# Two hybrid blocks in one kernel: the attention without its matmuls on a block of zeros

## The chip, the cores and the metric

The kernel runs on one core of one Trainium2 chip, as one program in one launch. The metric is the device time of that launch in microseconds (us), as the median of several runs; less is better. TensorE (PE) multiplies, VectorE (DVE) and ScalarE (ACT) work element by element, GpSimd (POOL) and SyncE (SP) do the rest and issue transfers. Each engine works through its own list of instructions in order; semaphores tie the lists together.

## The reference

Two blocks of two layers each follow one another on x of 1 x 256 tokens x 1024 features, all in fp32. The first block (a convolution mixer, a recurrent mixer and a mixture of experts) is not touched. The second block has feed-forward parts around a mixer with three kinds of attention:

```python
for l in range(DEPTH):            # DEPTH = 2
    h = h + 0.5 * swiglu(rms_norm(h, ffn1_norm[l]), ...)
    h = h + hybrid_mixer(rms_norm(h, mix_norm[l]), ...)
    h = h + 0.5 * swiglu(rms_norm(h, ffn2_norm[l]), ...)

def hybrid_mixer(u, ...):
    proj = u @ w_in
    o_a = dsa_attention(aq, ak, av, iq, ik, iw)      # 4 heads, the 64 best keys of a query
    o_b = moba_attention(bq, bk, bv)                 # 4 heads, causal (one block of 256 keys)
    o_c = forgetting_attention(cq, ck, cv, log_f)    # 8 heads, causal, with a decay
    o_c = o_c * jax.nn.sigmoid(cg)
    return jnp.concatenate([o_a, o_b, o_c], axis=-1) @ w_out
```

Each attention is softmax(scores) times v, for heads of 64 features.

## The kernel before, in words

Every large product is done in three matmuls on a high and a low part of both operands. Weights arrive through a ring of buffers ("raw"), ScalarE makes the high part (L670), VectorE the rest (L1053). In the second block TensorE runs `ffn` (L2073 to L2075 up, L1796 to L1800 down), then `mixer`, then `ffn` again, in each of two layers.

Within `mixer` the attention is done in eight **units** in a fixed order (`UNITS`, L76): a unit is one block of 128 queries (b = 0 or 1, so 128 or 256 keys) and one group of four heads. The order is b=0 groups 1, 2, 3, then b=1 groups 1, 2, 3, and last the two units of group 0, whose mask needs the choice of the best keys. They are numbered 0 to 7 here. Per unit u:

- `scores(u)` on TensorE: L2164 (q times k, a contraction over 64 rows), L2169 (decay) and L2173 or L2175 (mask) into two banks of `W`. It is written two units ahead: scores(u+2) stands behind the transposes of unit u.
- `maxima(u)` on VectorE, L1641: the row maxima, `amax`.
- `exponentials(u)` on ScalarE, L1007: `Sb`, with the sums.
- the transposes of `Sb` on TensorE, L2191, into banks 0 and 1 of `acc`.
- ScalarE copies them to `PT`, L1018. In ScalarE's list this copy stands behind exponentials(u+1).
- TensorE multiplies `PT` with v, L2201, 64 columns at a time, into bank 2 or 3 of `acc` ("the product with v" below).
- `finish(u)` on VectorE, L1623 to L1633, divides by the sums into `attn`.

In the same stretch VectorE picks the best keys (`best_keys` L1606 and L1608, `chosen_bias` L1614 and L1616) in four portions, in the iterations of units 0 to 3, each ahead of maxima(u+2). Iterations 4 to 7 have none.

Behind the units TensorE transposes `attn` (L1702), ScalarE and VectorE make its two parts (L676, L1068), and the out-projection begins (L1796).

TensorE's list for unit u is: a wait for finish(u-2), `keep_warm(4, u)`, a wait for exponentials(u), the transposes, scores(u+2), a wait for the copy, the product with v. `keep_warm` (L2143 to L2147) runs four matmuls of 256 columns, of a 128x128 block `zeros` against `xT_hi`, into the bank of `acc` that the product with v of this unit then overwrites. Nothing reads what they write. `zeros` is set once, at the start, by VectorE (L1140).

Of the kernel before, what the change touches and what calls it, by code (L numbers as in the profile page):

```python
# [8 lines left out]
F32 = mybir.dt.float32  # L9
F32R = mybir.dt.float32r  # L10
I32 = mybir.dt.int32

P = 128
SEQ = 256
# [131 lines left out]
def build_program(nc, A, out):  # L146
    ctx = ExitStack()
    with ctx:
# [3 lines left out]
        def at(name, shape, dt=F32):  # L152

            cols = 1
            for s in shape[1:]:
                cols *= s
            t = nc.alloc_sbuf_tensor_at(name, shape, dt, offset=place[0])
            place[0] += (cols * 4 + 31) // 32 * 32
            assert place[0] <= nc.sbuf_usable_end, name
            return t  # L160
# [11 lines left out]
        xT_hi = at("xT_hi", [P, KC, SEQ], F32R)  # L172
# [11 lines left out]
        wr = at("wr", [P, KC, NE])  # L184
        wr_hi = at("wr_hi", [P, KC, NE], F32R)
        wr_lo = at("wr_lo", [P, KC, NE], F32R)
        zeros = at("zeros", [P, P], F32R)
        lneps = at("lneps", [P, 1])
        rmeps = at("rmeps", [P, 1])
        onec = at("onec", [P, 1])  # L190
# [131 lines left out]
        acc = ctx.enter_context(nc.psum_tensor("acc", [P, 4, 512], F32))  # L322
# [336 lines left out]
        def _(act):  # L659
# [69 lines left out]
            for i, names in enumerate(VEC_SETS):  # L729
                n = sum(r for _, r in names)  # L730
                c0 = VEC_AT[names[0][0]]
                act.wait_ge(vec_ps, 1)
                last = s.activation(vecs[:, c0:c0 + n], acc[:, 1 + i, 0:n], ACT.Copy)
# [313 lines left out]
        def _(dve):  # L1047
            v = nc.vector
# [88 lines left out]
                dve.sem_inc(x_ready, 1)  # L1137


            v.memset(zeros[:].bitcast(F32), 0.0)  # L1140
            v.memset(lneps[:], LN_EPS)
            v.memset(rmeps[:], RMS_EPS)
            v.memset(onec[:], 1.0)
# [550 lines left out]
        def _(pe):  # L1694
            t = nc.tensor
# [127 lines left out]
            for i, names in enumerate(VEC_SETS):  # L1823
                n = sum(r for _, r in names)
                last = t.transpose(acc[:, 1 + i, 0:n], vrows[i][0:n, :], ident[0:n, 0:n])
# [18 lines left out]
            for k in range(CONV_A):  # L1844
# [3 lines left out]
                         stop=(k == CONV_A - 1)).then_inc(ev["summed"], 1)  # L1848
# [251 lines left out]
            def mixer(l, c0):  # L2100
# [23 lines left out]
                for b in range(TB):  # L2124
                    n = P * (b + 1)
# [14 lines left out]
                    last = t.matmul(out[:, P:2 * P], nlf_wide[:, 1, i, :], tri[:, 0:P], start=False, stop=True)  # L2140
                last.then_inc(mx["decay"], 1)

                def keep_warm(n, u):  # L2143


                    for _ in range(n):
                        t.matmul(acc[:, 2 + u % 2, 0:SEQ], zeros[:], xT_hi[:, 0, :], start=True, stop=True, skip_group_check=True)  # L2147

                def scores(u):
                    b, grp = UNITS[u]  # L2150
                    if u >= 2:

                        pe.wait_ge(mx["p"], (lay.times(8) + (u - 1)).v)
                    if grp == 0:
                        pe.wait_ge(mx["bias"], (lay.times(2) + (b + 1)).v)
                    if u == 1:
                        pe.wait_ge(mx["decay_sb"], (lay + 1).v)
                    n = P * (b + 1)
                    for h in (0, 1, 2, 3):

                        k, o = 2 * (u % 2) + h % 2, (h // 2) * n
                        hh = 4 * (grp - 2) + h
                        q, kk = ((h // 2, 2), (8 + h // 2, 10 + h // 2), (12 + hh // 2, 16 + hh // 2), (12 + hh // 2, 16 + hh // 2))[grp]
                        t.matmul(W[:, k, o:o + n], rows(q, h % 2, slice(b * P, (b + 1) * P)), rows(kk, h % 2, slice(0, n)),  # L2164
                                 start=True, stop=False)
                        if grp >= 2:

                            half = slice(HD * (h % 2), HD * (h % 2 + 1))
                            t.matmul(W[:, k, o:o + n], tri[half, P:2 * P], decay_rows[half, hh // 2, 0:n], start=False, stop=False)  # L2169
                        if h % 2:  # L2170
                            for kh, oh in ((k - 1, o), (k, o)):
                                if grp == 0:
                                    last = t.matmul(W[:, kh, oh:oh + n], ident_r[:], dsa_mask[:, b, 0:n], start=False, stop=True)  # L2173
                                else:
                                    last = t.matmul(W[:, kh, oh + P * b:oh + n], ident_r[:], causal_r[:], start=False, stop=True)  # L2175
                    last.then_inc(mx["s"], 1)
# [3 lines left out]
                for u in range(8):  # L2180
                    b, grp = UNITS[u]
                    if u >= 2:

                        pe.wait_ge(mx["at"], (lay.times(8) + (u - 1)).v)
                    keep_warm(4, u)
                    pe.wait_ge(mx["p"], (lay.times(8) + (u + 1)).v)
                    n = P * (b + 1)
                    for h in range(4):
                        for kb in range(b + 1):
                            o = h * n + kb * P  # L2190
                            last = t.transpose(acc[:, o // 512, o % 512:o % 512 + P], Sb[:, u % 2, h, kb * P:(kb + 1) * P], ident[:])  # L2191
                    last.then_inc(mx["t"], 1)
                    if u + 2 < 8:
                        scores(u + 2)
                    pe.wait_ge(mx["te"], (lay.times(8) + (u + 1)).v)
                    for i in range(4):
                        h = 2 * (i % 2) + i // 2
                        hh = 4 * (grp - 2) + h
                        col = (AV, BV + HD * h, CV + HD * hh, CV + HD * hh)[grp]
                        for kb in range(b + 1):  # L2200
                            last = t.matmul(acc[:, 2 + u % 2, i * HD:(i + 1) * HD], PT[:, i, kb * P:(kb + 1) * P], proj[:, kb, col:col + HD],  # L2201
                                            start=(kb == 0), stop=(kb == b))
                    last.then_inc(mx["o"], 1)
# [4 lines left out]
            for l in range(DEPTH):  # L2208
                c0 = N(C_LAYERS).plus(l, LAYER_CHUNKS)

                ffn(c0 + C_FFN1, N(0, (l, 2 * FF_GROUPS)), N(4, (l, 4)), 2 * l + 1,
                    lambda: turn_block(0, (rm["x0"], N(2, (l, 3)).v)))
                mixer(l, c0)
                ffn(c0 + C_FFN2, N(FF_GROUPS, (l, 2 * FF_GROUPS)), N(7, (l, 4)), 2 * l + 2)
# [23 lines left out]
```

## Time and profile before

| | us |
|---|---|
| median of 3 runs | 2420.2 |
| lowest, highest | 2419.14, 2425.11 |
| the profiled execution, its own time | 2426.17 |
| its span | 2424.5 |
| TensorE busy in the span | 2205.9 |
| attention of layer 0, scores to out-projection | about 1552 to 1606 |
| attention of layer 1, scores to out-projection | about 2137 to 2200 |

The span is that of the instructions on the engines; 1.7 us of the profiled execution's own time lie around it. TensorE's clock is granted at full (2.4 GHz, shown as 1.00) or at half (1.2 GHz, shown as 0.50); a stretch in which it changes shows a value between. The ends of matmuls are modelled, so that the busy time of TensorE is an upper bound of its work.

### The profile page before, as it was taken

The numbers are of one execution on the slowest core, as the hardware profiler recorded it, in microseconds if no ns is written. First come the engines' busy times: TensorE is split into PE (matmuls) and PEld (weight loads), VectorE is DVE, ScalarE is ACT, GpSimd is POOL, SyncE is SP. The second block draws the span as 40 slices with busy tenths as digits, with TensorE's granted clock in tenths as the row PEclk, the third lists the DMA queues.
The fourth block names the chain that finished last, engine by engine and source line by source line (L and its number), as shares of the span: only waits on it lengthen the run. The fifth ranks groups of instructions, "written<-read, shape, count | busy, mean of one in ns | idle before, by whom it ended". The sixth has DMA issues, their size and how long they took to land.

```text
span 2424.5 us, 29444 instructions
## 1 busy us (share of the span) xinstructions
PE 2205.9 (91%) x12373; PEld 1535.5 (63%) x12373; DVE 935.3 (39%) x1251; ACT 716.7 (30%) x924; POOL 71.4 (3%) x78
## 2 busy tenths in 40 slices
PE   8869999998765999999869999789999999888999
PEld 6553433333554343333359988669998998767998
DVE  4740000000575000000055457645555456754554
ACT  3621000000362000000033344444344335444332
POOL 2000000000000000000010002000000000100000
PEclk9979999999887999999989999899999999988999
DMA  7189999999618999999975545135554555404551
GB/s 257 44 346 412 421 421 420 421 421 421 253 69 347 398 421 420 421 421 421 421 251 191 178 158 157 43 106 182 184 190 157 184 176 163 133 1 137 193 177 66
DMA packets 194684, 618.47 MB, mean 255 GB/s; under 512 B 10377, under 2 KB 119057, under 8 KB 145425
## 3 DMA queue, kind: packets, MB, share of 16 engines
q1 hardware_dynamic: 192432, 612.01, 66.4%
q0 software_dynamic: 2144, 4.94, 0.8%
q8 instruction: 78, 1.28, 0.2%
q14 instruction: 30, 0.24, 0.0%
HBM read 615.86 MB, written 1.05 MB: 254 GB/s over the span
## 4 chain that ended last, share of the span: by engine, by line
PE 72%; DMA 14%; DVE 8%; ACT 3%; DVEq 2%; issue 1%; SPq 0%; ACTq 0%
PE W L1911 18%; PE W L2073 7%; PE W L2075 7%; PE W L2074 7%; DMA raw<-in_moe_w 5%; DMA moe_split<-in_moe_w 5%; DMA moe_own<-in_moe_w 4%; PE acc L1797 4%; PE acc L1796 4%; PE acc L1800 4%; PE W L1743 4%; PE W L1744 4%; PE W L1745 4%; PE W L1895 2%; PE acc L1904 2%
## 5 line engine op out<-in xcount | busy, mean ns | idle before, releaser
L1053 DVE TENSOR_TENSOR w_lo<-raw,w_hi 128x2048 fp32r<-128x2048 f32 (+2 forms) x216 | 462.2, 2143 | 440.7 <-ACT w_hi L670 439.6
L670 ACT ACTIVATE w_hi<-raw 128x2048 fp32r<-128x2048 f32 (+2 forms) x216 | 382.3, 1772 | 547.9 <-PE W L2075 303.8
L2073 PE MATMUL W<-xT_hi,w_hi 128*128 128x256 f32 x1408 | 399.3, 284 | 1.6 <-DVE xT_lo L1085 1.6
L2075 PE MATMUL W<-xT_hi,w_lo 128*128 128x256 f32 x1408 | 398.1, 283 | 0.0
L2074 PE MATMUL W<-xT_lo,w_hi 128*128 128x256 f32 x1408 | 398.1, 283 | 0.0
L1319 DVE TENSOR_TENSOR hid<-W,hid 128x512 f32<-128x512 f32 x32 | 22.1, 692 | 742.4 <-PE W L1911 742.4
L2073 PEld LDWEIGHTS W<-xT_hi,w_hi 128*128 128x128 f32 x1408 | 269.7, 192 | 3.9 <-issue 2.0
L2074 PEld LDWEIGHTS W<-xT_lo,w_hi 128*128 128x128 f32 x1408 | 269.8, 192 | 1.7
L2075 PEld LDWEIGHTS W<-xT_hi,w_lo 128*128 128x128 f32 x1408 | 269.8, 192 | 0.0
L1911 PE MATMUL W<-moe_split,xe 128*64 128x512 f32 x672 | 153.9, 597 | 10.8 <-DMA moe_split<-in_moe_w 9.3
L1743 PE MATMUL W<-w_hi,xT_hi 128*128 128x474 f32 (+1 forms) x400 | 154.6, 387 | 6.8 <-DVE w_lo L1053 4.8
L1744 PE MATMUL W<-w_lo,xT_hi 128*128 128x474 f32 (+1 forms) x400 | 154.7, 387 | 0.0
L1745 PE MATMUL W<-w_hi,xT_lo 128*128 128x474 f32 (+1 forms) x400 | 154.2, 385 | 0.0
L1911 PE MATMUL W<-moe_own,xe 128*64 128x512 f32 x608 | 138.8, 597 | 9.2 <-DMA moe_own<-in_moe_w 9.0
L1796 PE MATMUL acc<-w_hi,hT_hi 128*128 128x512 f32 x352 | 138.8, 394 | 1.5 <-DVEq L1477 1.5
L1797 PE MATMUL acc<-w_lo,hT_hi 128*128 128x512 f32 x352 | 139.5, 396 | 0.0
L1911 PE MATMUL W<-raw,xe 128*64 128x512 f32 x576 | 132.1, 597 | 7.3 <-DMA raw<-in_moe_w 7.2
L1911 PEld LDWEIGHTS W<-moe_split,xe 128*64 128x64 f32 x672 | 45.4, 136 | 114.4 <-issue 88.4
L1800 PE MATMUL acc<-w_hi,hT_lo 128*128 128x512 f32 x352 | 110.6, 395 | 0.0
L1911 PEld LDWEIGHTS W<-moe_own,xe 128*64 128x64 f32 x608 | 41.3, 137 | 103.5 <-issue 76.1
L803 ACT ACTIVATE xe<-W 128x512 f32<-128x512 f32 x32 | 19.1, 597 | 283.3 <-PE W L1895 283.3
L1911 PEld LDWEIGHTS W<-raw,xe 128*64 128x64 f32 x576 | 39.0, 136 | 96.9 <-issue 77.5
(363 smaller groups left out, 2691.0 us busy)
## 6 DMA issues: line engine op xcount, KB each, us to landing
moe_own<-in_moe_w SPq DMA_DIRECT2D x120, 1024.0 KB, 26.4
moe_split<-in_moe_w SPq DMA_DIRECT2D x120, 1024.0 KB, 26.6
raw<-in_moe_w SPq DMA_DIRECT2D x108, 1024.0 KB, 26.4
raw<-in_ffn_w_gate SPq DMA_DIRECT2D x44, 1024.0 KB, 5.3
raw<-in_ffn_w_up SPq DMA_DIRECT2D x44, 1024.0 KB, 5.3
raw<-in_ffn_w_down SPq DMA_DIRECT2D x44, 1024.0 KB, 4.9
moe_xt<-in_moe_w SPq DMA_DIRECT2D x36, 1024.0 KB, 26.4
raw<-in_w_in SPq DMA_DIRECT2D x32, 948.0 KB, 4.9
```

The costliest lines, as they stand in the source:

```text
L670: s.activation(w_hi[split_slot(c)][:, 0:cols], raw[slot_of(c)][:, 0:cols], ACT.Copy).then_inc(hi_ready, 1)
L1053: v.tensor_tensor(w_lo[split_slot(c)][:, 0:cols], raw[slot_of(c)][:, 0:cols], w_hi[split_slot(c)][:, 0:cols].bitcast(F32), ALU.subtract).t ...
L1743: t.matmul(out, a_hi, b_hi, start=first, stop=False)
L1744: t.matmul(out, a_hi, b_lo, start=False, stop=False)
L1745: return t.matmul(out, a_lo, b_hi, start=False, stop=last)
L1796: t.matmul(acc[:, 2 * b + n, :], a_hi(k)[:, tok], hi[:, cols], start=st, stop=False)
L1797: t.matmul(acc[:, 2 * b + n, :], a_hi(k)[:, tok], lo[:, cols], start=False, stop=False)
L1800: last = t.matmul(acc[:, 2 * b + n, :], a_lo(k)[:, tok], hi[:, cols], start=False, stop=sp_)
L1911: last = t.matmul(W[CAP * n:CAP * (n + 1), bank, :], stationary[:, kc, :], weights[:, at0 + 512 * n:at0 + 512 * (n + 1)], start=(kc == 0), ...
L2073: t.matmul(out, hi, xT_hi[:, kc, :], start=(kc == 0), stop=False)
L2074: t.matmul(out, hi, xT_lo[:, kc, :], start=False, stop=False)
L2075: return t.matmul(out, lo, xT_hi[:, kc, :], start=False, stop=(kc == KC - 1))
```

## The change

`keep_warm`, its call in the loop over the units, the block `zeros` and the memset that fills it are removed. Both waits that stood around the call stay, now next to each other. Buffers that were laid out behind `zeros` move by its size, and nothing else changes.

```diff
-        zeros = at("zeros", [P, P], F32R)
...
-            v.memset(zeros[:].bitcast(F32), 0.0)
...
-                def keep_warm(n, u):
-
-
-                    for _ in range(n):
-                        t.matmul(acc[:, 2 + u % 2, 0:SEQ], zeros[:], xT_hi[:, 0, :], start=True, stop=True, skip_group_check=True)
-
                 def scores(u):
...
                     if u >= 2:
 
                         pe.wait_ge(mx["at"], (lay.times(8) + (u - 1)).v)
-                    keep_warm(4, u)
                     pe.wait_ge(mx["p"], (lay.times(8) + (u + 1)).v)
```

TensorE's list in layer 0, from the transposes of unit 5 to the product with v of unit 7, before:

```order
L2191 MATMUL acc<-ident,Sb 128x128 x8
L2164 MATMUL W<-QKT 128x256 x2
L2173 MATMUL W<-dsa_mask,ident_r 128x256 x2
L2164 MATMUL W<-QKT 128x256 x2
L2173 MATMUL W<-dsa_mask,ident_r 128x256 x2
L2201 MATMUL acc<-proj,PT 128x64 x8
L2147 MATMUL acc<-xT_hi,zeros 128x256 x4
L2191 MATMUL acc<-ident,Sb 128x128 x4
L2201 MATMUL acc<-proj,PT 128x64 x4
L2147 MATMUL acc<-xT_hi,zeros 128x256 x4
L2191 MATMUL acc<-ident,Sb 128x128 x8
L2201 MATMUL acc<-proj,PT 128x64 x8
```

And the same place in the changed kernel (its lines have lower numbers):

```order
L2182 MATMUL acc<-ident,Sb 128x128 x8
L2156 MATMUL W<-QKT 128x256 x2
L2165 MATMUL W<-dsa_mask,ident_r 128x256 x2
L2156 MATMUL W<-QKT 128x256 x2
L2165 MATMUL W<-dsa_mask,ident_r 128x256 x2
L2192 MATMUL acc<-proj,PT 128x64 x8
L2182 MATMUL acc<-ident,Sb 128x128 x4
L2192 MATMUL acc<-proj,PT 128x64 x4
L2182 MATMUL acc<-ident,Sb 128x128 x8
L2192 MATMUL acc<-proj,PT 128x64 x8
```

Only the two groups of L2147 are gone here; no other instruction has changed its place. The program has 16 such groups in all, 8 in each layer.

## Rows read from the trace of the kernel before

**Rows 1.** The page: TensorE's busy time, and the granted clock in 40 equal slices.
```profile
PE 2205.9 (91%) x12373; PEld 1535.5 (63%) x12373; DVE 935.3 (39%) x1251; ACT 716.7 (30%) x924; POOL 71.4 (3%) x78
...
PEclk9979999999887999999989999899999999988999
```

**Rows 2.** L2147 alone, whole span (durations ns min/median/max, first and last start us):
```profile
L2147 PE MATMUL acc<-xT_hi,zeros x64: 278/336/561, 1556.2 to 2187.4; 128*128 128x256 f32 x64
```

**Rows 3.** Chain of work, layer 0, from unit 4 on (start us, us, what):
```profile
1580.61 1.22 DVE amax L1641
...
1583.93 1.03 ACT PT L1018
1585.01 2.00 PE acc L2201 x16
1587.01 0.78 PE acc L2147 x4
...
1592.18 1.23 DVE amax L1641
...
1595.49 0.61 ACT PT L1018
1596.14 1.10 PE acc L2201 x8
1597.25 0.53 PE acc L2147 x4
...
1599.77 2.01 PE acc L2201 x16
...
1606.46 0.50 PE acc L1796
```

**Rows 4.** Chain of work, layer 1, the same place.
```profile
2169.81 2.83 PE acc L2201 x16
2172.63 0.96 PE acc L2147 x4
...
2182.37 0.96 PE acc L2147 x4
...
2184.22 0.61 ACT PT L1018
2184.86 1.97 PE acc L2201 x8
2186.83 0.96 PE acc L2147 x4
...
2190.61 3.69 PE acc L2201 x16
...
2199.95 0.50 PE acc L1796
```

**Rows 5.** What TensorE waited for, layer 0, 1552 to 1611 (us, times, longest).
```profile
PE acc L2201 <- ACT PT L1018: 5.5, 4, 1.7
```

**Rows 6.** Timeline of TensorE: the transposes of `attn` in layer 0, in layer 1.
```profile
1602.60 1.97 PE L1702 MATMUL W<-ident,attn 128*128 128x128 f32 x16 [0.83 <-DVE attn L1627]
...
2195.12 3.39 PE L1702 MATMUL W<-ident,attn 128*128 128x128 f32 x16 [0.83 <-DVE attn L1627]
```

**Rows 7.** Busy time by stretch; behind the engines the granted clock, DMA share, GB/s.
```profile
1585.00:1587.00 2.00, 1.99 (x17) 2.00 (x18) 0.00 (x0) 1.35 (x8) 0.00 (x0) 1.00 0.00 0
1587.00:1590.50 3.50, 3.50 (x17) 2.60 (x15) 1.09 (x4) 0.97 (x1) 0.00 (x0) 0.51 0.00 0
...
1594.00:1597.30 3.30, 1.99 (x18) 1.75 (x17) 1.01 (x5) 1.99 (x8) 0.00 (x0) 1.00 0.00 0
1597.30:1600.70 3.40, 2.29 (x20) 2.05 (x20) 0.65 (x3) 1.02 (x1) 0.00 (x0) 1.00 0.01 2
...
1607.60:1611.00 3.40, 3.40 (x10) 2.66 (x9) 0.00 (x0) 0.00 (x0) 0.00 (x0) 0.50 0.00 0
...
2194.60:2198.00 3.40, 2.88 (x14) 2.88 (x15) 1.40 (x4) 1.22 (x3) 0.00 (x0) 0.50 0.00 0
2198.10:2201.50 3.40, 1.96 (x11) 1.46 (x10) 1.63 (x3) 2.52 (x4) 0.00 (x0) 1.00 0.00 0
```

**Rows 8.** Busy time of L2147 alone by stretch (TensorE, weight loads, clock).
```profile
1594.00:1597.30 3.30, 0.64 (x6) 0.46 (x5) 1.00 0.00 0
```

## Prediction

> **What bounds the kernel now.** I read the page first. TensorE is busy for 91% of the span, and its granted clock is below 0.9 of full in 8 of the 40 slices [rows 1]; a removed matmul can thus be worth its time, and a changed clock too. Next comes the removed line itself: 64 matmuls, in two layers, 278 ns at the least and 561 ns at the most [rows 2]. The two ends are the two clocks, so part of these matmuls ran at 1.2 GHz. Then the chain of work through both attentions. The reader should see that the chain does not pass through L2147 in units 0 to 4: VectorE, with the choice of the best keys and the maxima, leads up to the maxima of unit 5, and from these the chain goes through ScalarE to the product with v of unit 4, which starts at 1585.01 in layer 0 [rows 3]. From there on TensorE leads most of the way, and L2147 stands in the chain. The list of waits says the same for the earlier units: the product with v waits for ScalarE's copy, 5.5 us in 4 times [rows 5]. Last come the stretches around these places with their granted clock [rows 7].
>
> **The change, part by part.**
>
> The memset of `zeros` and the shift of the buffers behind it: nothing. It is one small VectorE instruction at the very start, where VectorE has nothing that anybody waits for.
>
> The groups of units 0 to 4 in both layers (10 of 16): nothing directly. They fill time in which TensorE would wait for ScalarE's copy or, for unit 0, for the first exponentials. Take the cover away (a faster choice of the keys) and each would cost its own 0.5 to 1.0 us.
>
> Layer 0, unit 5: 0.78 us [rows 3]. Behind it come the transposes, scores(7) and the maxima of unit 7, which VectorE has been idle for; all come earlier by the whole. Unit 6: nothing. Its product with v waits for ScalarE's copy, which stands behind the exponentials of unit 7, and these hang on the maxima at 1592.18; the group isn't in the chain. Unit 7: 0.53 us [rows 3]; the transposes, the copy and the last product with v follow one another without slack. Sum 1.31 us.
>
> Layer 1: the clock is at half from unit 5 on, and three groups are in the chain, units 5, 6 and 7, at 0.96 us each [rows 4]. Unit 6 is in it because at half clock the transposes end after the exponentials of unit 7 do. Sum 2.88 us. What is late next where a group goes is the same TensorE instruction behind it, so both sums pass on whole to the out-projection. Without any change of the clock the change is worth **1.31 + 2.88 = 4.19 us**.
>
> **What the clock does with the gap.** This is the unknown, and the trace of before has it only in neighbours. The same eight units ran under two clocks: from the product with v of unit 4 to the first matmul of the out-projection it took 1606.46 - 1585.01 = 21.45 us in layer 0 and 2199.95 - 2169.81 = 30.14 us in layer 1 [rows 3, 4]. That is 8.69 us for the same work, 1.57 of it in the dummies themselves (2.88 - 1.31). I call this part of the attention the tail.
>
> In layer 0 the clock was lost for one short piece: TensorE was recorded busy for 1.99 of 2.00 us with the product with v, and then stood at half clock in the next stretch [rows 7]. So busy time by the record is no guard: matmuls of 64 columns did not hold the clock. In 1594.0 to 1597.3 TensorE was busy for only 1.99 of 3.30 us, and the clock held [rows 7]; 0.64 of these 1.99 (overlaps counted) were dummies [rows 8], the others the transposes and the product with v of unit 6. Without them TensorE would be busy for about 1.99 - 0.64 = 1.35 us there, less than in any of the listed stretches in which the clock held. I therefore take it that layer 0's tail loses the clock from about unit 7 on. The price is the difference of the same instructions at both clocks: the last product with v 3.69 - 2.01 = 1.68 us [rows 3, 4], the transposes of `attn` 3.39 - 1.97 = 1.42 us [rows 6]. Together 3.10 us. From below it is bounded by nothing (the clock holds), from above by the whole tail going as layer 1's did: 30.14 - 2.88 = 27.26 us against 21.45, that is +5.81 us net for a layer instead of -1.31. Behind the transposes the out-projection could start at half clock as well, but it already spent 1607.6 to 1611.0 so [rows 7]; I take nothing more, and at most another 1.7 us, half of such a stretch.
>
> Layer 1's tail is at half clock already and can't lose more; I take -2.88 us. Why the clock came back in one layer and not in the other is not to be seen from the instructions, which are the same, so I take it that it varies between executions.
>
> A rule of the Trainium skill bears on this. The row: in 2194.6 to 2198.0 TensorE ran transposes alone (14, busy 2.88 of 3.40 us) at half clock, and from 2198.1 the clock was full, although the first matmul of the out-projection starts only at 2199.95 [rows 4, 7]; transposes brought the clock back. The Trainium skill, page "TensorE: Matmul & The Clock Gate", section "Part 4: PE-mode transpose", says the opposite, that transposes don't count as activity for the clock and full speed doesn't engage with them. By that rule the tail without dummies, mostly transposes and narrow products, would lose the clock in both layers, which is the slower rival below; the trace disagrees with it in this place.
>
> **The sum.** Against the profiled execution: -1.31 - 2.88 + 3.10 = -1.09 us, from 2426.17 to 2425.1. That execution lies 6.0 us above the median of 2420.2, about what one tail at half clock costs. If in a median run both tails go as layer 0's did, both would save 1.31 and pay 3.10: 2 x 1.79 = +3.6 us. The median of the changed kernel should lie between 2420.2 - 1.1 and 2420.2 + 3.6; I take the middle, **2421.4 us**.
>
> **The rivals.**
>
> 1. The clock is not touched. Then -4.19 us (2416.0), or -2.62 (2417.6) if both tails are like layer 0's. For it: in layer 0 the clock held through two more thin stretches, busy 1.99 of 3.30 and 2.29 of 3.40 us [rows 7]. Against it: dummies were in both.
>
> 2. The slower side: without dummies both tails fall to half clock from unit 5 on and stay there, as layer 1's did with them. From a median run with two tails like layer 0's that is 2 x 5.81 = +11.6 us, 2431.8. For it: layer 1 stayed at half clock for all of units 5 to 7 even with three groups of dummies in it [rows 4]. Against it: layer 0 came back within one stretch (1587.0 to 1590.5), in which wide scores and transposes did the work. It decides from the point at which both tails fall by unit 6; one alone gives +5.81 - 2.88 = +2.9 us and stays within what can be told from nothing.
>
> 3. The faster side: layer 1's tail gets the full clock by luck of its new timing: 21.45 - 1.31 = 20.14 us instead of 30.14, -10.0, with layer 0's -1.31 together -11.3 us, 2408.9 if the median run had such a tail. Against it: removing work that TensorE does is no reason for a higher clock.
>
> 4. The change does nothing: TensorE now waits where it multiplied zeros, the chain having named L2147 only because it was the instruction in front. Then 2420.2. Against it: ScalarE had been done with the exponentials of units 5 and 7 before L2147 began in either layer, by the chain's order.
>
> **How the numbers follow.** Forecast (partial loss of the clock) 0.46, no change of the clock 0.22, both tails lost 0.14, faster by the clock 0.06, nothing 0.12. A measurement of this kernel can tell about 0.3%, 7.3 us, from no change. The forecast, rival 1 and rival 4 all lie within it: same 0.80. Slower 0.14, faster 0.06. The range takes in rival 1's 2416.0 with some 2 us of scatter below, and above it the highest run of before (5 us over its median) on top of +3.6, so 2414.0 to 2429.0; the far ends of rivals 2 and 3 are left out.
>
> **What would show it.** In the profile after: L2147 gone and 64 matmuls fewer; units 0 to 4 with the same distances, and longer waits of TensorE for ScalarE's copy; the maxima of unit 7 about 0.8 us closer to the product with v of unit 4 in a layer at full clock; the tail at 20.1 us where the clock holds, about 23.2 with a late loss, 27.3 at half clock throughout. The granted clock of the stretches around units 6 and 7 tells which. Wrong would be: a tail shorter than 20 us, units 0 to 4 that take longer (the clock lost so early that TensorE leads there), or a time outside the range with both tails as before, which would put the cause somewhere else in the kernel.

## The result, and the profile after

The changed kernel takes 2426.23 us (median of 20 runs, 2423.4 to 2430.36), the kernel before 2419.9 us (20 runs, 2417.12 to 2428.48). The ratio is 1.0023 with a 95% interval of 1.0016 to 1.003: slower by 6.3 us, less than the 7.3 us that the prediction took as its bound for "same", but clear of zero: the interval leaves out 1. The forecast was 2421.4 in a range of 2414.0 to 2429.0.

The profiled execution of the changed kernel took 2430.36 us (span 2428.7), 4.2 us more than that of before (span 2424.5). It is the highest of the 20 runs, so what follows shows a bad case and not the usual one. Its page, TensorE's busy time and the granted clock in 40 equal slices, beside [rows 1]:

```profile
PE 2208.3 (91%) x12309; PEld 1536.5 (63%) x12309; DVE 937.9 (39%) x1250; ACT 716.6 (30%) x924; POOL 67.6 (3%) x78
...
PEclk9979999999887999999989999879999999988999
```

64 matmuls are gone, and TensorE is busy for 2.4 us **longer**. That alone says that the matmuls that are left took longer. Where, the chain of work through layer 0 shows (start us, us, what), beside [rows 3]:

```profile
1571.00 1.97 PE acc L2192 x8
1572.97 1.71 PE acc L2182 x8
1574.68 1.16 PE W L2156 x4
1575.84 0.85 PE W L2161 x4
...
1579.94 3.41 PE acc L2192 x16
...
1587.76 3.41 PE acc L2192 x16
...
1595.89 1.23 DVE amax L1639
...
1599.86 1.10 PE acc L2192 x8
1600.96 0.99 PE acc L2182 x8
...
1603.06 3.69 PE acc L2192 x16
...
1607.92 3.69 PE W L1700 x16
...
1613.00 0.50 PE acc L1794
```

L2192, L2182, L2156 and L2161 are the product with v, the transposes, the scores and the decay (L2201, L2191, L2164, L2169 before). From 1571.0, the product with v of unit 2, to the maxima of unit 7 at 1595.89, the chain is TensorE alone. Before, VectorE led there until the maxima of unit 5, at 1580.61, and TensorE waited for the copies. The granted clock of the same stretches, behind the five engines (us; busy time and instructions; clock):

```profile
1571.00:1577.00 6.00, 6.00 (x26) 4.86 (x26) 5.22 (x17) 1.93 (x8) 0.00 (x0) 0.50 0.00 0
1577.00:1583.00 6.00, 6.00 (x28) 5.07 (x28) 5.09 (x13) 1.16 (x3) 0.00 (x0) 0.50 0.02 4
1583.00:1590.00 7.00, 7.00 (x34) 6.10 (x33) 1.36 (x4) 4.28 (x17) 0.00 (x0) 0.50 0.00 0
...
1594.80:1601.50 6.70, 4.87 (x41) 4.29 (x42) 2.74 (x8) 2.53 (x9) 0.00 (x0) 1.00 0.00 0
1601.60:1611.80 10.20, 7.69 (x35) 6.76 (x33) 2.59 (x7) 2.99 (x5) 0.00 (x0) 0.50 0.00 1
```

and of the kernel before, for two of them:

```profile
1571.00:1577.00 6.00, 6.00 (x27) 4.86 (x26) 5.22 (x17) 2.80 (x9) 0.00 (x0) 0.51 0.00 0
1577.00:1583.00 6.00, 6.00 (x51) 5.09 (x50) 4.93 (x13) 1.26 (x6) 0.00 (x0) 1.00 0.02 4
```

Both kernels lost the clock near 1570. Before, it was back for 1577 to 1583, in which TensorE did 51 matmuls in 6 us; after, it stayed at half, 28 matmuls in the same 6 us, with TensorE recorded as busy throughout in both. It came back at 1594.8 and was lost again for the last product with v and the transposes of `attn`. In layer 1, the chain of the changed kernel from the product with v of unit 4 on, beside [rows 4]:

```profile
2174.39 3.67 PE acc L2192 x16
...
2187.73 0.61 ACT PT L1017
...
2188.38 1.97 PE acc L2192 x8
...
2193.17 3.69 PE acc L2192 x16
...
2197.68 3.69 PE W L1700 x16
...
2202.76 0.79 PE acc L1794
```

This tail is at half clock throughout, as it was before. With the distances from the timelines (us; "early" is from the product with v of unit 0 to that of unit 4, "tail" from there to the first matmul of the out-projection):

| profiled execution | early, layer 0 | tail, layer 0 | early, layer 1 | tail, layer 1 |
|---|---|---|---|---|
| before | 25.56 | 21.45 | 25.74 | 30.14 |
| after | 27.32 | 25.44 | 25.69 | 28.37 |
| difference | +1.76 | +3.99 | -0.05 | -1.77 |

The sum is +3.93 us, of 4.2 us between the two spans. So between these two executions the loss sits in the attention.

### The profile page after: what moved, and what is told of

Same layout as the page of the kernel before. It is cut to its first block, busy times and chain, and to the rows that moved or that the text cites. A ratio compares the mean times of both kernels' runs of the same rounds, so it can differ in the third digit from the quotient of the medians.

```text
span 2428.7 us, 29327 instructions
## 1 busy us (share of the span) xinstructions
PE 2208.3 (91%) x12309; PEld 1536.5 (63%) x12309; DVE 937.9 (39%) x1250; ACT 716.6 (30%) x924; POOL 67.6 (3%) x78
## 4 chain that ended last, share of the span: by engine, by line
PE 73%; DMA 14%; DVE 7%; ACT 3%; DVEq 2%; issue 1%; SPq 0%; ACTq 0%
PE W L1909 18%; PE W L2071 7%; PE W L2073 7%; PE W L2072 7%; DMA moe_own<-in_moe_w 5%; DMA moe_split<-in_moe_w 5%; PE acc L1795 4%; PE acc L1794 4%; PE acc L1798 4%; PE W L1741 4%; PE W L1742 4%; PE W L1743 4%; DMA raw<-in_moe_w 2%; PE W L1893 2%; PE acc L1902 2%
```

## The experiments

Each ran in turns with the kernel before, and its ratio is to that. There were three rounds: e1 to e4, then e5 to e8, both on one chip, and e9 to e11 on another. The kernel before had 2419.75 (30 runs), 2420.24 (20) and 2419.45 us (25) in them, with a mean clock of 0.960 to 0.961. Differences in us below are between medians of the same round. The column "clock" is the mean of the granted clock over all runs of a version. The last column belongs to one execution, the profiled one: its own time, and how much of it the attention took (the two early parts and the two tails, added).

| version | dummies | us, median (runs) | ratio, 95% interval | clock | profiled: own time, attention |
|---|---|---|---|---|---|
| the kernel before | 4 | see above | | 0.960 to 0.961 | 2426.17, 102.89 |
| the changed kernel | none | 2426.23 (20) | 1.0016 to 1.003 | 0.952 | 2430.36, 106.82 |
| e1_layout | none, zeros kept | 2428.27 (7) | 1.0023 to 1.0048 | 0.952 | 2424.9, 104.28 |
| e2_units0to4 | 4, units 0 to 4 | 2426.62 (12) | 1.0009 to 1.0036 | 0.954 | 2431.02, 107.03 |
| e3_units5to7 | 4, units 5 to 7 | 2423.08 (12) | 1.0002 to 1.0022 | 0.957 | 2426.37, 99.68 |
| e4_moved | 4, in the gap | 2426.28 (12) | 1.0005 to 1.0036 | 0.956 | 2423.39, 98.45 |
| e5_narrow | 4 of 64 columns | 2430.5 (5) | 1.0023 to 1.0052 | 0.954 | 2431.6, 108.80 |
| e8_two | 2 | 2431.17 (5) | 1.0034 to 1.0062 | 0.952 | 2431.17, 107.55 |
| e6_eight | 8 | 2421.67 (11) | 1.0 to 1.0018 | 0.961 | 2421.32, 97.11 |
| e7_both | 4, and 8 in four gaps | 2415.51 (11) | 0.9969 to 0.9988 | 0.963 | 2412.13, 91.95 |
| e9_gaponly | 8 in four gaps | 2416.45 (12) | 0.9973 to 0.9996 | 0.961 | 2416.52, 93.96 |
| e10_off57 | as e7_both, none ahead in units 5, 7 | 2412.0 (8) | 0.9959 to 0.9984 | 0.962 | 2411.51, 89.85 |
| e11_outfill | as e7_both, 8 more ahead of the out-projection | 2414.61 (12) | 0.9967 to 0.9987 | 0.964 | 2412.33, 91.01 |

The attention ranges over 19 us in these thirteen executions. The rest of the kernel, own time less attention, is 2320.2 to 2326.7 us in all of them. So the differences between the versions lie mostly in the attention, and the rest adds scatter of up to 6.5 us that doesn't follow the attention. A single profile is to be read by its attention, not by its time.

"In the gap" is behind scores(u+2), ahead of the wait for ScalarE's copy.

**Layout or dummies.** The change moves buffers too, so the calls were taken out alone:

```diff
-                    keep_warm(4, u)
```

> The calls of keep_warm are gone, the block of zeros and its memset stay, so that every buffer lies where it lay before. Clock theory (the loss of 6.3 us comes from TensorE's clock in the attention): the same as the changed kernel, about +6 us over the kernel before (ratio 1.0025). Layout theory (the shift of the buffers behind zeros costs the time): about the kernel before, within 2 us. In the trace of the clock theory at least one layer runs from the product with v of unit 2 or 3 to unit 5 at half clock, as the changed kernel did in layer 0.

2428.27 us, 8.5 us above the kernel before, and the same as the changed kernel within the intervals. So the shift of the buffers does not cause the loss; an effect of some 2 us of the shift isn't excluded. The profile holds what was expected of it in layer 1, where TensorE stood at half clock (0.51) for 20.4 us, from 2161.2 to 2181.6, units 3 to 5. It also shows that the early loss isn't in every execution: its early parts took 25.55 and 25.81 us, as before, and the tails 27.82 and 25.10.

**Which dummies.**

```diff
-                    keep_warm(4, u)
+                    if u < 5:          # e3_units5to7: if u >= 5
+                        keep_warm(4, u)
```

(The comments in this diff and the next two are not in the kernels; they say where a version differs.)

> Four dummies in units 0 to 4 only, where they are off the chain of work, none in units 5 to 7. If the clock is lost in units 2 to 4 first (the theory from the trace after, where layer 0 fell to half at 1570.9 and stayed there for 23.9 us), these dummies keep that stretch as before and the three on the chain are saved: between -3 and +2 us against before. If the tail (units 5 to 7) is where the clock is lost, as the prediction had it, the time is near the changed kernel's, +4 to +6 us.

> The complement: no dummies in units 0 to 4, four each in units 5 to 7. Theory of the early loss: it loses what the changed kernel loses in units 2 to 4 and pays for the dummies on the chain too, +5 to +8 us against before. Theory of the tail: the clock of the tail is held as before, 0 to +1 us.

Kept in units 0 to 4 only, the kernel is as slow as without any, +6.9 us, just above what the theory of the tail gave; kept in 5 to 7 only, +3.3 us, between the two theories and inside neither. Neither half does it alone. The early ones alone show no gain over none at all (+6.9 against +6.3 and +8.5), the late ones alone save about half of the loss, and it takes both to come back to the time before. That the late half is worth more is what the medians say; the two intervals overlap, so it isn't shown. The stretches show the division. With the early ones only (e2_units0to4), both tails, from unit 5 on:

```profile
1585.30:1612.00 26.70, 23.09 (x100) 19.84 (x99) 7.13 (x19) 7.99 (x20) 0.00 (x0) 0.50 0.00 1
2175.80:2203.00 27.20, 23.43 (x102) 20.18 (x101) 7.29 (x19) 8.32 (x22) 0.00 (x0) 0.50 0.00 1
```

With the late ones only (e3_units5to7), layer 1 in two pieces, units 2 to 5 and what follows:

```profile
2159.30:2183.20 23.90, 23.73 (x104) 19.98 (x104) 12.92 (x37) 8.40 (x28) 0.00 (x0) 0.50 0.00 1
2183.20:2199.00 15.80, 10.87 (x86) 9.42 (x84) 5.96 (x15) 6.65 (x16) 0.00 (x0) 1.00 0.01 1
```

In the first the clock is lost where the dummies are missing, in both tails (27.79 and 27.96 us), while the early parts take 25.54 and 25.74 us as before. In the second it is lost early for 23.9 us and then held, in the half with dummies; layer 0 lost it for 13.5 us around unit 4. Each of these is one execution, and the one of e2_units0to4 is near the top of its runs, which reach from 2418.8 to 2431.51 us.

**How much work, or how many instructions.**

```diff
-                        t.matmul(acc[:, 2 + u % 2, 0:SEQ], zeros[:], xT_hi[:, 0, :], ...)
+                        t.matmul(acc[:, 2 + u % 2, 0:HD], zeros[:], xT_hi[:, 0, 0:HD], ...)   # e5_narrow
-                    keep_warm(4, u)
+                    keep_warm(2, u)      # e8_two; e6_eight: 8
```

> The same four dummies at the same places, but of 64 columns instead of 256: as many instructions and weight loads, a quarter of the columns. Theory that the columns streamed hold the clock: they hold it hardly better than none, +4 to +6 us against before. Theory that it is TensorE being occupied at all, or the dummies holding back later work: the time of before, within 1.5 us.

> Two dummies instead of four. If the hold on the clock goes by the amount of work, halfway between before and the changed kernel, +2 to +4 us; if already two are enough, -1 us (half of the time on the chain saved).

> Eight dummies instead of four in each unit. On the chain they cost twice as much: at full clock another 1.3 us a layer. If more activity holds the clock better, the part of the tail that before spends at half clock shrinks (up to 8 us in a layer such as layer 1 of the profile before): between -4 and +2 us against before. If four are enough and the dummies only cost their time: +2.5 to +4 us.

Four narrow dummies are +10.3 us, more than was expected and not better than none. In its chain of work in layer 0 a group of them takes 0.46 to 0.55 us, nearly what four wide ones take at full clock [rows 3], and the last product with v and the transposes of `attn` behind it run at half clock:

```profile
1586.82 0.55 PE acc L2147 x4
...
1596.97 0.46 PE acc L2147 x4
...
1600.33 3.69 PE acc L2201 x16
...
1604.84 3.69 PE W L1702 x16
```

In layer 1 of the same profile TensorE is at half clock for the whole tail, which takes 30.93 us. So it isn't enough that TensorE has something in its queue, and the dummies don't help by holding back what comes later. Two wide ones are +10.9 us, outside what was expected: they take time on the chain and don't hold the clock. That is worse than none: the lowest of the five runs, 2430.92, lies above the highest of the 27 runs without dummies, 2430.6, though these ran in other rounds. The profile of e8_two has TensorE at half clock through units 2 to 5 in layer 0 and units 3 to 5 in layer 1, all of it recorded as busy:

```profile
1569.00:1592.90 23.90, 23.90 (x106) 20.49 (x106) 12.72 (x36) 7.93 (x27) 0.00 (x0) 0.50 0.01 1
2162.90:2183.40 20.50, 20.50 (x92) 17.00 (x90) 11.14 (x31) 8.01 (x27) 0.00 (x0) 0.50 0.00 1
```

Eight are +1.4 us: the clock is held about as well as by four (0.961 in both), and the four more stand on the chain. Their tails took 22.36 and 24.00 us. The interval, 1.0 to 1.0018, doesn't tell whether eight hold the clock a little better than four and so pay for a part of their own time. So by the medians most of the effect comes between two and four, and little behind it.

**Off the chain instead of on it.** If the dummies hold the clock, they can do so where TensorE waits anyway.

```diff
-                    keep_warm(4, u)      # kept in e7_both; in e10_off57 left out for u in (5, 7)
...
+                    if u in (2, 4, 6, 7):
+                        keep_warm(8, u)  # e4_moved: keep_warm(4, u) in every unit
                     pe.wait_ge(mx["te"], (lay.times(8) + (u + 1)).v)
```

> Four dummies in every unit, but behind scores(u+2) and ahead of the wait for ScalarE's copy, where TensorE waits anyway in most units. Clock theory: they are as much activity as before and cost nothing where TensorE waits more than 0.55 us for the copy (units 6 and 7 in both layers, 1.1 us and more), only in unit 5 do they stand in TensorE's way: the clock as before and about 0.5 us saved per layer and group, -1 to -3 us against before. If only the place ahead of the transposes counted, +3 to +6 us.

> The four dummies ahead of the transposes as before, and eight more behind scores(u+2) in units 2, 4, 6 and 7, where TensorE waits 1.1 us or more for ScalarE's copy. Clock theory: the additional ones cost nothing at full clock (1.0 to 1.1 us in a gap of 1.1 to 1.8 us) and hold the clock through the narrow products that follow, so -2 to -6 us against before. Rival: at half clock they take 2 us and overrun the gap, and the clock falls all the same: +1 to +4 us.

> Only the eight dummies behind scores(u+2) in units 2, 4, 6 and 7; the four ahead of the transposes are gone in all units. If the filled gaps alone hold the clock, both tails run at full clock without the dummies on the chain, 1.3 us a layer less than with both: about -7 us against before. If the tail needs both (as the spread of the version with four moved dummies suggests), it falls in part of the executions: 0 to +5 us.

> As the version with both places, without the four ahead of the transposes in units 5 and 7, the two that stand in the chain. Clock held without them: -2.6 us against the version with both, so -7 us against before. Clock lost in unit 5, where there is no gap to fill: between -1 and +4 us against before.

Four in each gap (e4_moved) missed: +6.5 us, with the widest spread of all, 2416.19 to 2431.97. Its profile has half clock from behind the product with v of unit 3 to unit 5 in both layers, for 20.5 and 17.0 us, and why the same count holds less there was not settled. Eight in four gaps beside the four ahead (e7_both) came out as expected: -4.7 us. Both tails run at full clock from unit 5 to their end:

```profile
1583.00:1602.00 19.00, 16.10 (x130) 14.36 (x129) 6.91 (x19) 7.39 (x17) 0.00 (x0) 1.00 0.00 1
2163.20:2186.00 22.80, 19.36 (x154) 17.10 (x153) 8.40 (x22) 11.90 (x33) 0.00 (x0) 1.00 0.00 1
```

They take 20.03 and 19.86 us. The rival's part in it is seen as well: at half clock in unit 4 of layer 0 the eight took 1.81 us and overran the gap. Without the four ahead anywhere (e9_gaponly) the result is 2416.45 us, -3.0: less than the 7 us hoped for. In its profile the tail of layer 1 did without them (18.80 us), but layer 0 was at half clock from unit 3 to unit 5 and took 27.45 us early and 21.98 in the tail. e10_off57 leaves out just the two groups on the chain, and gave 2412.0 us, -7.5. It ran in the same round as e9_gaponly: seven of its eight runs lie at 2413.36 or below, nine of the other's twelve at 2415.44 or above. So the four ahead in the remaining units, 0 to 4 and 6, are together worth their place. Its chain in layer 0:

```profile
1585.00 1.01 PE acc L2147 x8
1586.01 1.73 PE acc L2204 x16
1587.74 0.88 PE acc L2192 x8
...
1595.87 0.90 PE acc L2192 x8
1596.79 1.03 ACT PT L1018
1597.87 2.01 PE acc L2204 x16
...
1604.56 0.50 PE acc L1796
```

(L2204 is the product with v, L2192 the transposes here. The row at 1585.00 is the group in the gap of unit 4.) The tails are 18.71 and 18.82 us, shorter than those of e7_both by 1.32 and 1.04. In the chain of e7_both the two groups that are gone took 0.53 us each, 1.06 a layer at full clock, and that is the 1.04. The 1.32 of layer 0 has in it 0.22 us by which the product with v of unit 4 was longer in e7_both (1.95 against 1.73), where the clock had only just come back. The medians differ by 3.5 us where 2.6 was expected, on different chips and with intervals that overlap. So e10_off57 has the fastest median and beats the kernel before, but isn't shown to beat e7_both.

**The start of the out-projection.** On top of the edit of e7_both:

```diff
+                for _ in range(8):
+                    t.matmul(acc[:, 0, 0:SEQ], zeros[:], dsa_mask[:, 1, 0:SEQ], start=True, stop=True, skip_group_check=True)
                 wait_xT(N(6, (l, 4)))
```

> As the version with both places, with eight more dummies between the transposes of attn and the out-projection, where TensorE waits 1.4 to 1.9 us for the low part. Clock theory: the piece of 3.4 us at half clock at the start of the out-projection, 1.7 us a layer, goes in the executions that have it: -1 to -3.5 us against the version with both, -6 to -8 us against before. Otherwise equal to the version with both, -4.7 us.

2414.61 us, against 2415.51 of e7_both on another chip: nothing that can be told apart. In its profile the piece at half clock is gone in both layers, but it is gone in those of e9_gaponly and e10_off57 too, which have no such dummies. Inconclusive.

## Why the prediction was right, and where its terms were off

**What bounds the kernel.** Right: VectorE ahead of unit 4's product, TensorE behind it, and the dummies in the chain there, those of units 5 and 7 in layer 0 and of units 5 to 7 in layer 1.

**The dummies' own time.** Right in layer 0 within 0.3 us: the groups of units 5 and 7 took 1.06 us together in e7_both, at full clock, and 1.04 us came back in e10_off57's layer 1. The term of 1.31 took a group that ran partly at half clock, 0.78 us, for the price at full. In layer 1 the distance from the product with v of unit 5 to that of unit 6 fell from 6.00 to 5.05 us, and from there to unit 7's from 5.75 to 4.79, so units 6 and 7 gave their 0.96 us each. Yet the tail shortened by only 1.77 us where 2.88 was the term. The rest is clock: the product with v of unit 4 took 3.67 us where it had taken 2.83, and the transposes of `attn` 3.69 against 3.39; the clock went a little earlier and came back a little later. That the tail "can't lose more" was too strong by these 1.1 us.

**What the clock does with the gap.** The mechanism was right, and its place half so. The late loss came as described: the last product with v at 3.69 and the transposes of `attn` at 3.69 us in layer 0. The term of 3.10 us for it measured (3.69 - 2.01) + (3.69 - 1.97) = 3.40 us. The step that failed is in the part by part: "The groups of units 0 to 4 in both layers (10 of 16): nothing directly", and with it the assumption that the clock is lost "from about unit 7 on". The hidden dummies cost nothing and were still worth something: without them layer 0 stayed at half clock from unit 2 to unit 5, TensorE took the lead from VectorE, and the early part grew by 1.76 us and the tail of layer 0 by 3.99 instead of 3.10 - 1.31 = 1.79. The experiment with the late dummies alone (+3.3 us, interval 0.5 to 5.3) is the price of leaving the early ones out, by itself. The profiles agree as far as they go: in the six with at least four wide dummies ahead in units 0 to 4 no early part took more than 26.60 us, and in three of the five with none ahead there (the changed kernel, e3_units5to7, e9_gaponly) one took 27.3 us or more. The prediction named this only among the signs of its being wrong, as units 0 to 4 that take longer because TensorE leads there, and put no price on it. By that sign of its own it was wrong here.

**The sum.** Profile against profile the forecast was -1.09 us and the measurement +4.2. The difference of 5.3 us is the early parts with 1.7, layer 0's tail with 2.2, layer 1's with 1.1 and 0.3 outside the attention. Against the median +3.6 was the upper value and +1.2 the middle; measured was +6.3, five times the forecast. Taking the middle between a profile 6.0 us above its median and that median was the weaker choice: in its usual execution the kernel before holds the clock better (0.960 to 0.961) than in the profiled one (0.957), so has more to lose. With the rest of the kernel at 2323.3 us, the middle of the thirteen, the attention of a median run is by my estimate 96.6 us before and 102.9 after; the profile of before had 102.89 already. That profile was also taken as one tail at half clock above the median; but 6.0 us is less than the 8.69 us between its own two tails. The range of 15 us held the time by its width: it was drawn up to the highest run of before, for scatter, and not for a larger loss, so that the time fell inside it is in part luck.

**The rivals.** The clock not touched (2416.0): out, mean clock 0.952 against 0.960. Both tails lost entirely (2431.8): not in the median, but it happens. In the profile of e2_units0to4, at 2431.02 us, they took 27.79 and 27.96 us, where the prediction had 27.26. The change doing nothing: out. Faster by luck of the clock: no run of 20 was below 2423.4.

**Transposes and the clock.** The prediction read from its rows that transposes bring the clock back. The profile after shows it once more, and once not. In layer 0 TensorE ran 16 transposes at half clock, 1607.92 to 1611.61, and the out-projection that followed ran at full (0.50 us for its first matmul at 1613.00). In layer 1 the same 16 ended at 2201.36, and the first matmul behind them, at 2202.76, took 0.79 us, so was at half clock still. The Trainium skill, page "TensorE: Matmul & The Clock Gate", section "Part 4: PE-mode transpose", says that transposes don't count as activity for the clock; the returns at 2198.1 before and by 1613.00 after speak against that for these fp32 transposes. What isn't separated is the product with v, which ends 0.8 to 1.2 us ahead of them each time, and why the clock didn't return in layer 1 stays open.

## What to carry to other kernels

An instruction that is off the chain of work is not free of effect on TensorE: in this kernel matmuls removed from a wait slowed the work behind it, by its clock (+3.3 us for leaving out those of units 0 to 4 alone). So before removing or adding filler, list the granted clock of each stretch beside the chain, at both levels, in more than one execution, and price a lost clock by the same instructions at the other level. If filler is wanted, try it in waits that are longer than it is, not ahead of work that is ready: here eight matmuls in four waits, with only the two groups on the chain gone, gave -7.5 us against before. The wait alone is no guarantee, since four in every wait and none ahead gave +6.5 us. And measure the amount: two of these matmuls were worse than none, and four well better.

## What the runs showed of the hardware that was not expected

- Busy time by the record doesn't tell the clock: with two dummies TensorE was recorded busy for 23.90 of 23.90 us and stayed at half clock all through. A part of this is circular, since at half clock the same work fills more of the time; but being busy throughout didn't bring the clock back.
- Neither the presence of filler nor its time on the chain decides: four dummies of 64 columns took 0.46 to 0.55 us, four of 256 columns 0.53 to 0.78 us in the chain of layer 0, and the narrow ones gave 2430.5 us against 2420.24. Two of 256 columns didn't hold the clock either (2431.17).
- Single executions of one kernel differ by more than 10 us: 2414.1 to 2426.82 us in 30 runs of the kernel before. The clock has a part in it (its eight runs above 2425 us in the three rounds had a clock of 0.956 to 0.958, where the mean was 0.960), and so has the rest of the kernel, 6.5 us between thirteen profiles. One profile is one draw.
